# The decay exponents of a Mamba-2 mixer: from a broadcast DMA with two GpSimd passes to two masked GpSimd products and two TensorE matmuls

## What was changed

The exponents are now made as a matrix product. With `after[r, s] = (r > s)` as weights and `am[r, l] = a[r] * (r <= l)` as the moving operand, `seg[s, l]` is the sum of `a[r]` over `s < r <= l`, in a PSUM bank of its own (`seg_b`). `a` is split into a high and a low fp32r part; GpSimd makes both masked products `am_hi` and `am_lo` (128 x 512 each), TensorE adds two matmuls of 512 columns for each chunk and step, and ScalarE takes the exponential from PSUM. The DRAM tensor, its transpose, copy and store, and the broadcast DMAs are gone; SyncE no longer waits for `decay_ready` between the weight loads. VectorE splits `a` and copies `after` once, ahead of the loop. `am_hi` and `am_lo` have one buffer each, and so has `seg_b`.

```diff
-        acum_rows = nc.dram_tensor("acum_rows", (NT * SSM_H, P), F32, kind="Internal").ap()
-        acum_steps = acum_rows.rearrange("(c i h) l -> c i (h l)", c=NT, i=HEADS)
...
-        m0_b, m1_b, spare_b, y_b = bank[4:8]
+        m0_b, m1_b, seg_b, y_b = bank[4:8]
...
@@ SyncE
-                def load_acum(i, u):
-
-                    sp.dma_start(seg_of[u % 2], acum_steps[u, bass.ds(i, 1)].to_broadcast([P, HPG * P]).rearrange(
-                        "p (k n) -> p k n", k=2)).then_inc(rows_in[u % 2].sem, 16)
...
-                        if p in SEG_AFTER:
-                            u = SEG_AFTER.index(p)
-                            sp.wait_ge(decay_ready.sem, decay_ready.at(i, u + 1))
-                            load_acum(i + u // 2, (u + 2) % NT)
...
@@ GpSimd
-                    def make_seg(u):
-
-                        pool.wait_ge(rows_in[u % 2].sem, rows_in[u % 2].at(i, u // 2 + 1))
-                        of = seg_of[u % 2].rearrange("p k (h c) -> p k h c", h=2)
-                        at = heads(a_all, u).rearrange("p (k h) -> p k h", k=2)
-                        pool.tensor_tensor(of, of, at.unsqueeze(3).to_broadcast([P, 2, 2, P]), ALU.subtract).then_inc(
-                            seg_ready.sem, 1)
-                        pool.wait_ge(seg_ready.sem, seg_ready.at(i, 2 * u + 1))
-                        pool.tensor_tensor(of, of, tri.unsqueeze(1).unsqueeze(1).to_broadcast([P, 2, 2, P]), ALU.mult).then_inc(
-                            seg_ready.sem, 1)
+                    def make_am(u):
+
+                        pool.wait_ge(seg_ready.sem, seg_ready.at(i, u))
+                        pool.tensor_tensor(am_hi[:], bcast_mid(tri, HPG), bcast_inner(heads(aa_hi, u).bitcast(F32), P),
+                                           ALU.mult)
+                        low = heads(aa_lo, u).bitcast(F32).rearrange("p (k h) -> p k h", k=2)
+                        pool.tensor_tensor(am_lo.rearrange("p k (h c) -> p k h c", h=2),
+                                           tri.unsqueeze(1).unsqueeze(1).to_broadcast([P, 2, 2, P]),
+                                           low.unsqueeze(3).to_broadcast([P, 2, 2, P]),
+                                           ALU.mult).then_inc(am_ready.sem, 1)
...
@@ ScalarE
-                act.activation(a_all[:], cum[:, 0], ACT.Copy).then_inc(acum_ready.sem, 1)
...
-                act.wait_ge(acum_ready.sem, acum_ready.at(2))
-                act.activation(acum_t, spare_b[:, 0:P], ACT.Copy).then_inc(acum_ready.sem, 1)
-                act.wait_ge(acum_ready.sem, acum_ready.at(3))
-                act.dma_start(acum_rows, acum_t).then_inc(acum_out.sem, 16)
...
                     def make_decay(u):
-                        act.wait_ge(seg_ready.sem, seg_ready.at(i, 2 * u + 2))
+                        act.wait_ge(seg_ready.sem, seg_ready.at(i, u + 1))
                         act.wait_ge(mix_ready.sem, mix_ready.at(i, u))
-                        act.activation(decay.rearrange("p (k h) c -> p k (h c)", k=2), seg_of[u % 2], ACT.Exp).then_inc(
+                        act.activation(decay.rearrange("p a b -> p (a b)"), seg_b[:], ACT.Exp).then_inc(
                             decay_ready.sem, 1)
...
@@ VectorE, ahead of the loop
+                dve.wait_ge(a_ready, 1)
+                ch.link(dve.tensor_copy(aa_hi, a_all[:]))
+                dve.tensor_tensor(aa_lo, a_all[:], aa_hi.bitcast(F32), ALU.subtract).then_inc(after_ready, 1)
                 dve.wait_ge(consts_in, 64)
+                dve.tensor_copy(after_r[:], after).then_inc(after_ready, 1)
...
@@ TensorE
-                project(0, 2, 0, KT // 4)
-                pe.wait_ge(acum_ready.sem, acum_ready.at(1))
-                pe.transpose(spare_b[:, 0:P], av, ident).then_inc(acum_ready.sem, 1)
-                project(0, 2, KT // 4, KT)
+                project(0, 2)
...
+                    def seg(u):
+                        pe.wait_ge(am_ready.sem, am_ready.at(i, u + 1))
+                        pe.wait_ge(decay_ready.sem, decay_ready.at(i, u))
+                        pe.matmul(seg_b[:], after_r[:], am_hi[:].rearrange("p a b -> p (a b)"), start=True, stop=False)
+                        pe.matmul(seg_b[:], after_r[:], am_lo, start=False, stop=True).then_inc(seg_ready.sem, 1)
...
+                    seg(0)
                     project(i, 4)
...
                     turn_xb(2)
+                    seg(1)
                     project_vz(0)
...
                     y_and_state(1)
+                    seg(2)
                     project_vz(2)
...
                     scores(2)
+                    seg(3)
                     y_and_state(2)
```

More of the change, by code:

```diff
@@ L58 @@
 NPAR = 22
-SEG_AFTER = (2, 3, 5, 6)
 E = 32
@@ L324, in decoder_layer @@
         cbm = loop_mem.take(P)
+        dT_at = loop_mem.at - P - 3 * GW - NT * T
         def parts(name, shape, base, at):
@@ L334, in decoder_layer @@
         spots = ((keep_base, 18432), (big_base, loop_mem.at), (big_base, loop_mem.at + 2 * D))
-        acum_t = big[:, loop_mem.at + 4 * D:loop_mem.at + 4 * D + P]
+        after_r = parts("after_r", [P, P], big_base, loop_mem.at + 4 * D)
         assert loop_mem.at + 4 * D + P <= 24576
-        seg_of = (aux[:, 3 * T:4 * T].rearrange("p (k n) -> p k n", k=2), dT[:, 2:4, 0:2 * P])
+        am_hi = parts("am_hi", [P, HPG, P], aux_base, 3 * T)
+        dT_low = parts("dT_low", [P, NT, T], big_base, dT_at)
+        am_lo = dT_low[:, 2:4, 0:2 * P]
+        aa_hi = dT_low[:, 1, 0:P].rearrange("p (c h) -> p c h", c=NT)
+        aa_lo = dT_low[:, 3, 2 * P:3 * P].rearrange("p (c h) -> p c h", c=NT)
         wm_hi = [parts(f"wm_hi{n}", [P, KT, P], base, at) for n, (base, at) in enumerate(spots)]
@@ L356, in decoder_layer @@
         hhi_ready, hlo_ready = sem("hhi_ready"), sem("hlo_ready")
-        pick_in, dtp_ready, dtp_read = sem("pick_in"), sem("dtp_ready"), sem("dtp_read")
-        rows_in = [Signal(sem("rows_in0"), NT // 2, 16, 16), sig("rows_in1", NT // 2, 16)]
+        after_ready, pick_in, dtp_ready, dtp_read = sem("after_ready"), sem("pick_in"), sem("dtp_ready"), sem("dtp_read")
         dt_ready, dt_read, a_ready, cums_ready, decays_ready = (
             sem("dt_ready"), sem("dt_read"), sem("a_ready"), sem("cums_ready"), sem("decays_ready"))
-        acum_ready, acum_out = Again(dt_read, 2), rows_in[0]
         dist_ready, dist_read, dist_out, lam_ready = sem("dist_ready"), sem("dist_read"), sem("dist_out"), sem("lam_ready")
@@ L378, in decoder_layer @@
         m1_ready, m1_read = sig("m1_ready", 8), sig("m1_read", 8)
+        am_ready = sig("am_ready", 4)
         xs_ready = sig("xs_ready", 4)
-        seg_ready, decay_ready = sig("seg_ready", 8), sig("decay_ready", 4)
+        seg_ready, decay_ready = sig("seg_ready", 4), sig("decay_ready", 4)
         scores_ready, logits_ready = sig("scores_ready", 4), sig("logits_ready", 4)
@@ L588, in _ @@
                 load(7)
-                def load_acum(i, u):
-                    sp.dma_start(seg_of[u % 2], acum_steps[u, bass.ds(i, 1)].to_broadcast([P, HPG * P]).rearrange(
-                        "p (k n) -> p k n", k=2)).then_inc(rows_in[u % 2].sem, 16)
-                sp.wait_ge(acum_out.sem, acum_out.at(0, 0))
-                load_acum(0, 0)
-                load_acum(0, 1)
                 load(8)
@@ L616, in _ @@
                     sp.dma_start(mraw[:, p % MRAW], w_tail[m]).then_inc(piece_in[p % MRAW].sem, 16)
[L617 to L620, removed]
                 sp.dma_start(y_blocks[HEADS - 1], x_rows[0:2 * P, :]).then_inc(y_filled, 16)
@@ L628, in _ @@
             def _(pool):
-                prime(pool, seg_ready, xs_ready, gidx_ready, sidx_ready, pickb_ready, picks_ready, *spare_used[0:2])
+                prime(pool, am_ready, xs_ready, gidx_ready, sidx_ready, pickb_ready, picks_ready, *spare_used[0:2])
                 pool.wait_ge(decays_ready, 3)
+                pool.wait_ge(after_ready, 1)
                 with pool.Fori(0, HEADS) as i:
@@ L661, in make_xs @@
                                            ALU.mult).then_inc(xs_ready.sem, 1)
-                    make_seg(0)
+                    make_am(0)
                     for u in range(NT):
                         if u < NT - 1:
-                            make_seg(u + 1)
+                            make_am(u + 1)
                         make_xs(u)
@@ L1190, in _ @@
             def _(pe):
-                prime(pe, proj_done, sums_ready, m0_ready, m1_ready, scores_ready, ydiag_ready, osum_ready,
+                prime(pe, proj_done, sums_ready, m0_ready, m1_ready, seg_ready, scores_ready, ydiag_ready, osum_ready,
                       gpiece_used, tx_ready, ta_ready, txs_ready, tas_ready)
@@ L1234, in free_proj @@
                     if isinstance(j, int) and j == HEADS and use >= 2:
-                        if use == 3:
+                        if use == 2:
+                            pe.wait_ge(decay_ready.sem, decay_ready.at(HEADS - 1, 4))
+                        else:
```

(10 more changed lines are left out.)

## The computation

```python
def step(state, inp):
    xk, dtk, ak, bk, ck = inp
    acum = jnp.cumsum(ak, axis=1)
    seg = acum[:, :, None] - acum[:, None, :]
    decay = jnp.exp(jnp.where(causal, seg, -jnp.inf))
    cb = jnp.einsum('blgn,bsgn->blsg', ck, bk)
    mix = cb[..., None] * decay * dtk[:, None]
    y_diag = jnp.einsum('blsgr,bsgrp->blgrp', mix, xk)
    y_off = jnp.einsum('blgn,bgrpn->blgrp', ck, state) * jnp.exp(acum)[..., None]
    ...
```

## Baseline

| | |
|---|---|
| time, median of 3 runs (lowest, highest) | 1887.96 us (1886.89, 1889.65) |
| profiled execution: its time, its span | 1889.65 us, 1887.5 us |
| TensorE matmul busy | 1832.3 us, 97% of the span |
| VectorE busy | 1127.1 us, 60% |
| ScalarE busy | 943.7 us, 50% |
| GpSimd busy | 355.2 us, 19% |
| mean granted TensorE clock | 0.992 |
| DMA of the `acum` rows | 32 of 256 KB, median 4.1 us and 3.6 us from issue to landing |

### Its profile

One profiled execution on the slowest core, in us unless ns is written; L12 is line 12 of the kernel. 1 busy time (PEld: TensorE's weight loads), 2 busy tenths in 40 slices (PEclk: granted clock), 3 DMA queues, 4 the chain that ended last, 5 costly groups with the idle time before them and its releaser, 6 DMA issues.

```text
span 1887.5 us, 27246 instructions
## 1 busy us (share of the span) xinstructions
PE 1832.3 (97%) x8597; PEld 1298.1 (69%) x8597; DVE 1127.1 (60%) x1363; ACT 943.7 (50%) x1312; POOL 355.2 (19%) x401
## 2 busy tenths in 40 slices
PE   7999999999999999997999999999999999999998
PEld 5888887887887888886655665566556655665563
DVE  6768768767867333456754665466546554555456
ACT  4766676676677222324543554355434543455441
POOL 0332321322330000013110212021202121212010
PEclk8999999999999999998999999999999999999999
DMA  5231332232241322457999999999999999999998
GB/s 190 96 120 62 113 119 91 84 131 91 73 143 56 101 95 94 156 196 281 380 421 422 422 421 421 422 421 421 421 421 422 421 421 421 421 422 421 421 419 347
DMA packets 95230, 520.07 MB, mean 276 GB/s; under 512 B 13364, under 2 KB 20700, under 8 KB 44888
## 3 DMA queue, kind: packets, MB, share of 16 engines
q1 hardware_dynamic: 87528, 501.08, 66.6%
q0 software_dynamic: 6944, 16.36, 2.3%
q10 hardware_dynamic: 720, 2.16, 0.3%
HBM read 511.52 MB, written 25.51 MB: 285 GB/s over the span
## 4 chain that ended last, share of the span: by engine, by line
PE 80%; DMA 11%; DVE 5%; issue 3%; ACT 2%; SPq 0%; DVEq 0%; ACTq 0%; POOL 0%; POOLq 0%
PE bank L1831 19%; PE bank L1256 15%; PE bank L1636 10%; DMA big<-in_w 9%; PE bank L1286 7%; PE bank L1851 7%; PE bank L1860 6%; PE bank L1683 2%; PE bank L1843 2%; DVE w_lo L2391 2%; PE bank L1331 2%; PE bank L1314 1%; PE bank L1781 1%; PE bank L1397 1%; DVE x_lo L2403 1%
## 5 line engine op out<-in xcount | busy, mean ns | idle before, releaser
L2391 DVE TENSOR_TENSOR w_lo<-big,w_hi 128x2048 fp32r<-128x2048 f32 x141 | 322.0, 2292 | 209.4 <-ACT w_hi L2096 207.4
L2096 ACT ACTIVATE w_hi<-big 128x2048 fp32r<-128x2048 f32 x141 | 268.8, 1918 | 231.7 <-DMA big<-in_w 219.4
L1851 PE MATMUL bank<-big,keep 128*64 128x512 f32 x896 | 203.1, 598 | 0.0
L1256 PE MATMUL bank<-h_hi,wm_hi 128*128 128x512 f32 x416 | 171.7, 413 | 0.0
L2391 DVE TENSOR_TENSOR w_lo<-keep,w_hi 128x2048 fp32r<-128x2048 f32 x48 | 109.8, 2292 | 103.4 <-ACT w_hi L2096 103.1
L1256 PE MATMUL bank<-h_hi,wm_lo 128*128 128x512 f32 x416 | 163.0, 392 | 0.0
L1256 PE MATMUL bank<-h_lo,wm_hi 128*128 128x512 f32 x416 | 162.4, 390 | 0.0
L1831 PE MATMUL bank<-w_hi,x_hi 128*128 128x512 f32 x512 | 144.0, 403 | 3.7 <-DVE w_lo L2391 3.7
L2096 ACT ACTIVATE w_hi<-keep 128x2048 fp32r<-128x2048 f32 x48 | 92.2, 1921 | 106.5 <-DMA keep<-in_w 96.8
L1851 PEld LDWEIGHTS bank<-big,keep 128*64 128x64 f32 x896 | 60.0, 136 | 117.8 <-issue 117.8
L1831 PE MATMUL bank<-w_lo,x_hi 128*128 128x512 f32 x512 | 138.0, 391 | 0.0
(11 more groups left out here) (364 smaller groups left out, 3560.1 us busy)
## 6 DMA issues: line engine op xcount, KB each, us to landing
big<-in_w SPq DMA_DIRECT2D x290, 1024.0 KB, 13.2
keep<-in_w SPq DMA_DIRECT2D x94, 1024.0 KB, 14.7
big<-in_w_mix SPq DMA_DIRECT2D x72, 512.0 KB, 3.3
keep<-in_w_tail SPq DMA_DIRECT2D x44, 512.0 KB, 3.3
keep<-in_x SPq DMA_DIRECT2D x8, 512.0 KB, 5.1
aux<-acum_rows SPq DMA_DIRECT2D x16, 256.0 KB, 4.1
big<-acum_rows SPq DMA_DIRECT2D x16, 256.0 KB, 3.6
keep<-y_tok SPq DMA_DIRECT2D x4, 1024.0 KB, 14.5
```

The source lines that it names most:

```text
L1256: ins = pe.matmul(to[:], w[:, k], h[:, k], start=(k == 0 and w is hi and h is h_hi), stop=(k == KT - 1 and w is lo))
L1851: ins = pe.matmul(bank[2 * (c // 2)][r, :], x_s[:, n % 4, CS * (n // 4):CS * (n // 4 + 1)], raw[s][:, c * 512:(c + 1) * 512], start=False, ...
L2096: act.activation(w_hi[:, s], raw[r], ACT.Copy).then_inc(hi_ready, 1)
L2391: dve.tensor_tensor(w_lo[:, s], raw[r], w_hi[:, s].bitcast(F32), ALU.subtract).then_inc(lo_ready, 1)
```

## Timing with the edit

New time over old: 1.0053, so slower.

The changed kernel takes 1897.95 us (median of 4 runs, 1897.67 to 1899.43) against 1888.43 us before (4 runs, 1886.89 to 1889.65): 9.5 us slower, ratio 1.0053 with a 95% interval of 1.0039 to 1.0067.

The account below looks back on a forecast made before the run. TensorE bounds the kernel: 14.6 us of added matmuls plus 2 us for changes of kind, less 3 to 4 us for the hole and 0.3 us for the transpose, make about +13 us: 1901 us, 8 in 10 within 1895.5 to 1907.

Parts of the forecast that it names:

- TensorE is the bound: Mixer loop: TensorE is busy for 99.20 us of a 100 us window at full granted clock, other engines have room.
- GpSimd's waits for DMA: Mixer loop: the removed DMA waits, 73.3 us for one of two buffers, lie off the path and free nothing.
- The output stage and the experts handed nothing back: After the mixer: the output stage is TensorE-bound, 100.00 us busy of 100, so the experts start later by as much.
- the single buffers stall nothing: Mixer loop: each new pair of products has a projection or more of time before TensorE needs it, so no stall.
- the 1.3 us that the prediction carried over: Mixer loop: GpSimd's two passes stay at about 1.3 us each.
- what the fourth pair costs extra: Ahead of the third chunk's matmuls: changes of kind between fp32 matmuls may cost 0.25 us more, 2 us in all.
- small waits that are not shown as idle: TensorE's small matmuls: hidden waits for old exponents, if over 2 us a step, give about 1884 us; chance 0.02.
- The predicted +13 us: Whole kernel: the sum of what the change adds and gives back, about +13 us.
- Its slots: Mixer loop on TensorE: two matmuls per chunk at 0.229 us each, 1.83 us a step, 14.6 us in 8 steps.
- its hole: Ahead of the third chunk's matmuls: the fourth pair fills TensorE's 0.50 us idle piece, 3 to 4 us back.
- the 0.3 us for the transpose ahead of the loop: Ahead of the mixer loop: the removed transpose gives back some 0.3 us.
- removing them frees nothing: Mixer loop: taking away GpSimd's DMA waits, 73.3 us for one of two buffers, gains no time.

## Afterwards

### Why the prediction was right on the time, and which of its steps were wrong

**The main cause.** TensorE sets the pace of the mixer loop, and the change puts 64 more matmuls of 512 columns on it. The kernel before with nothing taken away and only these matmuls added took 1897.82 us against 1888.60 us for the kernel before in the same job, and the changed kernel took 1897.95 us against 1888.43 us: the matmuls alone make the slowdown. A third matmul for each chunk, on top of the change, added another 7.7 us (0.24 us for each of 32; by the step 0.88 us for four, 0.22 us each). The removed DMA of the rows saved 8.5 MB of traffic and no time that the changed kernel keeps.

**Right: TensorE is the bound, and GpSimd's waits for DMA lay off its path.** The prediction read 99.20 us busy of 100 in the loop and one piece of idle time a step in the chain of waits, the hole of 0.40 to 0.50 us ahead of the third chunk's matmuls, and did not count GpSimd's 73.3 us of waiting for DMA as a gain. The output stage and the experts handed nothing back: they took 1286.4 us after the change and 1287.7 us before.

**Right: the single buffers stall nothing.** TensorE shows 0.0 us idle ahead of the new matmuls, and the kernel whose pairs wait for no semaphore has a step of 70.25 us against 70.35 us; that 0.1 us is all that the waits for GpSimd and ScalarE could cost. GpSimd's new passes took 1.04 us each and not the 1.3 us that the prediction carried over from the old ones, without effect on the time.

**Mis-sized: what the fourth pair costs extra.** The prediction added 0.25 us a step, 2 us in all, because the pair ahead of the third chunk's matmuls stands between matmuls of another kind, plain fp32; it was an estimate that no row stood behind. In the changed kernel's timeline the four pairs take, start to start, 0.48, 0.55, 0.65 and 0.57 us, where two slots of a row are 0.46 us. The three with a slow first matmul stand behind fp32 matmuls, but what follows them is faster by about as much: the projection behind the second and third pair by 0.08 and 0.17 us (4.28 to 4.19 us, 4.44 to 4.27 us), and the eight matmuls behind the fourth by 0.11 us. The last shows against the changed kernel without its matmuls, where no wait stands ahead of the eight either. TensorE's timelines, first of that kernel, then of the changed kernel:

```profile
426.00 1.10 PE L1326 MATMUL bank<-keep 128*128 128x64 f32 x8
426.94 0.65 PE L1330 MATMUL bank<-keep,big 128*128 128x256 f32 x2
```

```profile
435.68 1.00 PE L1321 MATMUL bank<-keep 128*128 128x64 f32 x8
436.51 0.65 PE L1325 MATMUL bank<-keep,big 128*128 128x256 f32 x2
```

From start to start the eight take 0.94 us and 0.83 us. So the slow first matmul was there before, in the group behind, and the pair took it over: of the fourth pair's 2 us next to nothing is new.

**Missed: small waits that are not shown as idle.** The prediction put them at nothing in its sum and named them only as the way to a faster kernel, if they came to over 2 us a step. They exist at a tenth of that. Ahead of the first chunk's product of C and B (`cb`) TensorE waited for ScalarE's last SiLU, of which the trace of the kernel before shows only longer matmul groups (timelines of TensorE and of ScalarE, 398 to 399.3 us):

```profile
398.48 0.49 PE L1296 MATMUL bank<-cst,big 128*128 128x128 f32 x3
398.94 0.48 PE L1323 MATMUL bank<-big 128*128 128x128 f32 x2
```

```profile
398.20 0.61 ACT L776 ACTIVATE big<-big 128x512 f32<-128x512 f32 x1
```

The SiLU ends at 398.81 us and `cb` (L1323) starts at 398.94 us, 0.13 us behind, and so it is in the first seven of the eight steps; with the pairs, added to the kernel before or in the changed kernel, `cb` starts 0.42 us or more behind, and no longer waits. From the start of the transposes to `cb`, and from there to the next projection, it is 0.46 + 0.24 us before and 0.33 + 0.14 us after: 0.23 us a step that the first pair, placed ahead of that projection, takes up. The Trainium skill (Perfetto Trace Analysis, section "Tensor Engine Instruction (MATMUL, LD_WEIGHTS)") says that the end of a matmul is estimated from the instruction's size and not observed, so an idle column of zero doesn't exclude waits; these rows agree.

**The sum, step by step.** A step of the loop grew by 1.23 us: the pairs +2.25 us, of which 0.36 us were taken over from the groups behind them; the wait for VectorE ahead of the third chunk -0.43 us (it is shown as 0.40 us idle); the first chunk -0.23 us. Eight steps make 9.8 us. The predicted +13 us was too high by about 2 us for the fourth pair and by 1.8 us for the waits at the SiLU. Its slots (14.6 us, against 15.1 us) and its hole (3 to 4 us, against 3.5 us) were sized well; the 0.3 us for the transpose ahead of the loop is too small to be read apart.

**Wrong: "removing them frees nothing".** It held for the DMA waits and not for the whole old path. The changed kernel without its matmuls took 1884.72 us against 1888.60 us, a step 68.66 us against 69.12 us. The cause is GpSimd's passes slowing VectorE. The exponentials themselves were not late: in the kernel before, ScalarE had those of the third chunk 5.5 us before VectorE began the product that TensorE waited for. Timelines of ScalarE and of VectorE:

```profile
423.68 0.61 ACT L813 ACTIVATE keep<-aux 128x512 f32<-128x512 f32 x1
```

```profile
429.76 0.69 DVE L1075 TENSOR_TENSOR keep<-keep,big 128x512 f32<-128x512 f32 x1
```

What that product lacked was VectorE's time. In the kernel before, GpSimd starts when the DMA lands and works through seven instructions in a row, four of them 512 columns wide, just when VectorE prepares the second chunk. Timelines of the kernel before, GpSimd and then VectorE:

```profile
411.55 1.70 POOL L642 TENSOR_TENSOR aux<-aux,a_all 128x512 f32<-128x512 f32 x1 [6.17 <-DMA aux<-acum_rows]
413.32 1.29 POOL L645 TENSOR_TENSOR aux<-aux,cst 128x512 f32<-128x512 f32 x1
414.57 1.06 POOL L656 TENSOR_TENSOR keep<-big,dtv 128x256 f32<-128x256 f32 x1
```

```profile
413.39 0.29 DVE L1051 TENSOR_TENSOR big<-bank,cst 128x128 f32<-128x128 f32 x1 [1.04 <-PE bank L1323]
413.77 1.39 DVE L1075 TENSOR_TENSOR keep<-keep,big 128x512 f32<-128x512 f32 x1
415.08 0.83 DVE L1041 TENSOR_TENSOR big<-big 128x256 f32<-128x256 f32 x1
415.83 1.10 DVE L1045 SCALAR_TENSOR_TENSOR big<-big,smalls,keep 128x512 f32<-128x512 f32 x1
```

The same instructions in the changed kernel without its matmuls, where GpSimd's last instruction of this stretch ends at 409.87 us (VectorE's timeline):

```profile
409.68 0.74 DVE L1062 TENSOR_TENSOR keep<-keep,big 128x512 f32<-128x512 f32 x1
410.35 0.41 DVE L1028 TENSOR_TENSOR big<-big 128x256 f32<-128x256 f32 x1
410.97 0.75 DVE L1032 SCALAR_TENSOR_TENSOR big<-big,smalls,keep 128x512 f32<-128x512 f32 x1 [0.22 <-ACT keep L771]
```

1.39 + 0.83 + 1.10 us against 0.74 + 0.41 + 0.75 us: 1.4 us lost by VectorE in three instructions. The delay reaches the third chunk by way of ScalarE. In the kernel before ScalarE waits for VectorE's last product of this stretch (L1118), so its own next conversion of weights (L709) comes later, and VectorE waits for that and then works without a pause up to the product of the third chunk. Timelines of ScalarE and VectorE:

```profile
417.80 0.42 ACT L836 ACTIVATE yn<-big 128x256 f32<-128x256 f32 x1 [2.39 <-DVE big L1118]
```

```profile
420.39 1.23 DVE L969 TENSOR_TENSOR wm_lo<-big,wm_hi 128x1024 fp32r<-128x1024 f32 x1 [0.42 <-ACT wm_hi L709]
```

With GpSimd's passes cut to 8 columns a head and everything else of the kernel before left in place, DMA included, the product of the third chunk began 1.1 us earlier in the step (39.2 us and not 40.3 us behind the loop's matmul on `ones`), more than the 0.43 us that TensorE had waited for it; the step was 68.67 us and the kernel took 1884.85 us against 1889.39 us. Within the measurement this is all that the old path cost, and none of it is the DMA's. That TensorE waited for this product shows as well when it is made earlier in VectorE's order: the hole goes, though the kernel then takes 1893.13 us, as TensorE waits for what VectorE put off.

**Why this missed step hardly moved the time.** Both remedies fill the same hole. Freed of GpSimd's old passes, VectorE is in time for TensorE; with the pairs, TensorE is late enough for VectorE. The matmuls cost 9.2 us on top of the kernel before (the hole pays for a part) and 13.2 us on top of the change without them (1897.95 - 1884.72 us; here only the waits at the SiLU pay). Either way the end is 1898 us. The prediction took the hole as the pairs' to fill, which is right for the sum, and read it as worth nothing to the rest, which is right only while the pairs are there. It had not weighed this, so that the error does not show in the number is luck.

**What the changed kernel still pays.** GpSimd's new passes slow VectorE too. Timelines of the changed kernel, GpSimd and then VectorE:

```profile
425.11 1.04 POOL L625 TENSOR_TENSOR am_hi<-cst,dT_low 128x512 fp32r<-128x512 f32 x1 [6.38 <-PE bank L1294]
426.11 1.04 POOL L628 TENSOR_TENSOR dT_low<-cst,dT_low 128x512 fp32r<-128x512 f32 x1
```

```profile
425.13 1.03 DVE L1067 TENSOR_TENSOR st<-st,eps 128x1 f32<-128x1 f32 x1
426.20 1.03 DVE L1068 TENSOR_SCALAR aux<-aux,st 128x128 f32<-128x128 f32 x1
434.79 0.69 DVE L1059 TENSOR_TENSOR keep<-keep,big 128x512 f32<-128x512 f32 x1
```

The same two instructions take 0.16 and 0.29 us in the kernel before. The product of the third chunk (L1059) ends 0.20 us before TensorE starts on it at 435.68 us, against 0.10 us in the kernel before, where TensorE waited for it. So about 0.1 us more on VectorE would open the hole again; no run tried it.

### What to carry to other kernels

A step that moves work from idle engines to the one that sets the pace costs that engine's full slot, less only the waits it happens to fill; take the slot from the distance of starts in a row of such instructions (0.229 us here, 0.22 us measured), and count each hole once, whoever fills it. A slow first instruction after a change of kind may only move from the group behind to the new one: compare both groups. Before a side engine's waits are called free, look at what it does once released: GpSimd waited for DMA at no cost, but its passes put VectorE behind, and TensorE did wait for VectorE. Moving one instruction forward in a full queue shows what a hole waits for, but pays only if what is put off has slack.

### What the runs showed of the hardware that was not expected

VectorE is slowed beside a busy GpSimd by the kind of its operands. In the rows above, instructions with two SBUF inputs took 1.39, 0.83 and 1.10 us and not 0.74, 0.41 and 0.75 us, while the one with an input in PSUM (L1051, `big<-bank,cst`) took its 0.29 us beside a running GpSimd pass, as it does in all 32 places of the loop. By the Trainium skill, SBUF — State Buffer, section "Who interferes with whom", a VectorE instruction with two SBUF inputs contends with a GpSimd instruction that reads SBUF, one with at most one and outside the two-port modes doesn't, and which of the two is blocked goes by the order of issue. The trace agrees in the main: L1075 started at 413.77 us, the GpSimd pass beside it ended at 414.61 us, and 0.84 us of waiting and its own 0.74 us would give 1.58 us, where 1.39 us were seen. The kind of operand is not the whole of it: one tensor_scalar of 2 columns, with a single SBUF input, took 0.81 us beside a pass in the kernel before and 0.17 us alone, and in which mode it ran no trace shows. ScalarE's instructions in the same stretch kept their times.
